# Moving the weight requests of two heads and the new tokens' score products to other steps of the attention stage

**Trace summary.** How to read it: one execution, slowest core, us unless ns; L and a number is a source line. 1 busy time by engine, 2 the same in 40 slices (tenths; PEclk the granted TensorE clock), 3 DMA queues, 4 the chain that set the end, 5 groups by cost and what they waited for, 6 DMA issues and landing times.

```text
span 1546.8 us, 26412 instructions; the slowest of 8 cores (1534.8 to 1546.8 us)
## 1 busy us (share of the span) xinstructions
PE 1433.9 (93%) x8887; PEld 766.6 (50%) x8887; DVE 826.5 (53%) x1537; ACT 582.7 (38%) x1273; POOL 296.2 (19%) x360
## 2 busy tenths in 40 slices
PE   5999996999649999998999999999999999999997
PEld 3445553565435544444555554554554454454443
DVE  2124435666664465555343436547656656656776
ACT  4554344565304556665222214430120121121564
POOL 2111214253362344453000001100000000000111
PEclk9999998999969999999999999999999999999999
DMA  9552242431372224113512033549999999930122
GB/s 217 129 103 83 96 84 51 75 74 40 71 148 78 65 63 106 35 36 90 123 41 42 1 80 124 107 86 191 153 168 181 159 167 184 160 91 33 57 81 82
DMA packets 60186, 152.91 MB, mean 99 GB/s; under 512 B 14164, under 2 KB 35801, under 8 KB 54936
## 3 DMA queue, kind: packets, MB, share of 16 engines
q0 software_dynamic: 8352, 43.52, 17.7%
q10 hardware_dynamic: 1540, 44.00, 14.4%
q1 hardware_dynamic: 50164, 63.71, 14.0%
HBM read 173.70 MB, written 65.01 MB: 154 GB/s over the span
## 4 chain that ended last, share of the span: by engine, by line
PE 80%; DMA 7%; issue 4%; DVE 3%; ACT 3%; SPq 2%; POOL 1%; DVEq 0%; ACTq 0%; POOLq 0%
PE psum L288 73%; DMA smk<-ks 1%; DMA xu<-x 1%; DMA lscr<-stT 1%; PE psum L636 1%; SPq L1925 1%; ACT x2T L1276 1%; DMA xr<-x 1%; PE psum L816 1%; DMA ml<-lscr 1%; PE psum L689 1%; PE psum L723 1%; PE psum L763 1%; ACT jk L1266 1%; DVE sc L1363 0%
## 5 line engine op out<-in xcount | busy, mean ns | idle before, releaser
L288 PE MATMUL psum<-wm,rT 128*128 128x512 bf16 (+1 forms) x1088 | 240.6, 380 | 0.1
L288 PE MATMUL psum<-h2T,wm 128*128 128x411 bf16 (+1 forms) x1280 | 224.3, 337 | 1.1 <-ACT h2T L1232 1.1
L1609 DVE TENSOR_TENSOR xb<-psum,xb 128x512 f32<-128x512 f32 (+1 forms) x272 | 185.7, 689 | 45.0 <-DVE xb L1609 26.3
L1255 ACT ACTIVATE rl<-psum 128x411 f32<-128x411 f32 (+1 forms) x160 | 82.0, 513 | 317.5 <-PE psum L288 317.4
L288 PE MATMUL psum<-wr,hT 128*128 128x512 bf16 x768 | 186.9, 391 | 0.5 <-DVE rt L1675 0.5
L288 PEld LDWEIGHTS psum<-h2T,wm 128*128 128x128 bf16 x1280 | 123.9, 97 | 101.0 <-issue 3.7
L288 PEld LDWEIGHTS psum<-wm,rT 128*128 128x128 bf16 (+1 forms) x1088 | 104.5, 97 | 127.5 <-issue 5.5
L1618 DVE TENSOR_TENSOR rT<-psum,rl 128x411 bf16<-128x411 f32 (+1 forms) x160 | 93.6, 586 | 132.1 <-ACT rl L1255 132.1
L288 PE MATMUL psum<-hT,wqk 128*128 128x512 bf16 x640 | 154.1, 386 | 2.6 <-ACT q0T L1085 2.6
L288 PE MATMUL psum<-hT,t1w 128*128 128x411 bf16 (+1 forms) x640 | 119.2, 339 | 0.0
L288 PEld LDWEIGHTS psum<-wr,hT 128*128 128x128 bf16 x768 | 72.6, 101 | 79.9 <-issue 9.2
(11 more groups left out here) (212 smaller groups left out, 1973.4 us busy)
## 6 DMA issues: line engine op xcount, KB each, us to landing
ks<-ck ACTq DMA_DIRECT2D x16, 1023.5 KB, 29.6
vs<-cv ACTq DMA_DIRECT2D x16, 1023.5 KB, 25.2
wm<-w_up POOLq DMA_DIRECT2D x8, 1024.0 KB, 30.9
wm<-w_dn POOLq DMA_DIRECT2D x8, 1024.0 KB, 24.9
y<-xb SPq DMA_DIRECT2D x16, 512.0 KB, 2.6
kt<-rk SPq DMA_DIRECT2D x17, 432.0 KB, 3.2
xr<-x SPq DMA_DIRECT2D x14, 512.0 KB, 3.7
wr<-w_ret POOLq DMA_DIRECT2D x6, 1024.0 KB, 13.2
```

The lines of the kernel that those rows point to most:

```text
L288: ins = T.matmul(out, lhsT=l, rhs=r, start=(i == 0), stop=(i == n - 1))
L1255: A.activation(out=rl[nu % 4][:, 0:w], in_=ps[:, nu % 4, 0:w], func=AF.Relu).then_inc(*act_up("rl", j, fi, bi))
L1609: V.tensor_tensor(out=xv, in0=ps[0:rows, bank_of["dn", j, t, hf], :], in1=xv, op=ALU.add).then_inc(*dve_dn("dadd", j, t, hf))
```

**Old kernel.**

| what | value |
|---|---|
| three runs | 1543.98, 1645.4, 1677.6 us; median 1645.4 |
| profiled execution, its time | 1547.88 us |
| its span (slowest core) | 1546.8 us, cores 1534.8 to 1546.8 |
| TensorE busy | 1433.9 us, 93% |
| VectorE, ScalarE, GpSimd busy | 826.5, 582.7, 296.2 us |
| TensorE in the chain that ended last | 80%; DMA 7%, issue 4% |
| attention steps | about 190 to 472 us |

**Reference program.**

```python
h = rms_norm(x, ln1)
rq, rk, rv, rg, aq, ak, av, gr, ga = jnp.split(h @ w_in_l, split_idx, axis=-1)
...
# prompt: banded attention in strided streams, group g, all four heads
s = jnp.einsum('bdnihe,bdnche->bdnhic', qs, kk) * (E ** -0.5) + b_full
m = jnp.max(s, axis=-1, keepdims=True)
p = jnp.exp(s - m)
den = jnp.sum(p, axis=-1, keepdims=True)
o = jnp.einsum('bdnhic,bdnche->bdnihe', p, vv) / jnp.swapaxes(den, 3, 4)
...
# new tokens: 127 gathered rows of the cache and the new row, per group and head
kf = jnp.concatenate([k_buf.astype(jnp.float32), k_new], axis=1)
kg = jnp.take(kf, jnp.maximum(idx, 0), axis=1)
s = jnp.einsum('bthe,btjhe->bthj', q, kg) * (q.shape[-1] ** -0.5) + bias[None, None]
...
alpha = jax.nn.softmax(jnp.stack(lses, axis=0), axis=0)  # over the three groups
att_out = jnp.sum(alpha[..., None] * jnp.stack(outs, axis=0), axis=0)
...
```

**Modification.** The third head's weights are requested at step 26 instead of 20, the fourth's at step 45 instead of 35. The new tokens' products of head h stand at steps 20h+13, 16 and 19 (24, 27 and 30 for the first head) instead of 20h+28, 34 and 40; their loads are issued four steps ahead instead of six, and the sum stands two steps behind instead of one. The small projections of a head (the new tokens' queries and keys, and the last keys of the prompt) change their order, so that the new tokens' come first.

```diff
@@ -409,7 +409,7 @@
     LEAD = 6
-    NEW_AT = [20 * h + 28 + 6 * g for h in range(4) for g in range(3)]
+    NEW_AT = [20 * h + (24 if h == 0 else 13) + 3 * g for h in range(4) for g in range(3)]
     EXTRA = [[] for _ in range(NIT)]
@@ -419,7 +419,7 @@
     for h in range(4):
-        for i, it in enumerate((("kc1", h), ("smA", h), ("kc0", h), ("smQ", h))):
+        for i, it in enumerate((("smA", h), ("smQ", h), ("kc1", h), ("kc0", h))):
             EXTRA[20 * h + (16 + i if h == 0 else 3 + 3 * i)].append(it)
@@ -1485,7 +1485,7 @@
             for n in range(12):
-                if s == NEW_AT[n] + 1:
+                if s == NEW_AT[n] + 2:
                     dve_new_scores(n)
@@ -1777,10 +1777,10 @@
-            if s == 20:
-                pool.wait_ge(*at("g", "smQ", 0))
+            if s == 26:
+                pool.wait_ge(*at("g", "kc0", 0))
                 load_head(2)
-            if s == 35:
+            if s == 45:
                 pool.wait_ge(*at("g", *qk_item(39)))
                 load_head(3)
@@ -2003,7 +2003,7 @@
             for n in range(12):
-                if s == NEW_AT[n] - 6:
+                if s == NEW_AT[n] - 4:
                     sp_new_first(n)
```

**Estimate beforehand.** TensorE was taken to bound the kernel nearly everywhere, waiting in two places of the attention. 12 + 13 - 2 = 23 us off the profiled 1547.88 gave 1525 us, range 1505 to 1546.

**Effect.** The edit hardly moved the run time (-0.26%).

The changed kernel takes 1542.16 us (median of 20 runs) against 1546.51 us of the kernel before (20 runs): a ratio of 0.9974, 95% interval 0.9965 to 0.9984. It is faster by 0.26%, some 4 us, where 23 us were forecast. The median of 1645.4 us told ahead came from three runs of which two were disturbed; comparisons here leave such runs out.

A forecast was written before the change was run, and what follows sets the result against it.

The forecast's parts named there:

- the first head's statistics: Turn from head one to two: with the third head's weights requested six steps later, the 14.11 us transfer takes about 1.8; 12 us gained.
- the tail: Last head's values, GpSimd setting the pace: three products of 1.27, 1.25, 1.26 us and 9.28 us of idling go; 13 us gained.
- the deduction of 1 to 2 us: Attention: products in full stretches, loads four steps ahead, fourth head's weights perhaps meeting second head's statistics; 1 to 2 us off the gain.
- strongest way to the other side: Fourth head's request slows second head's statistics, 12 us; products hold GpSimd's queue some 5 us in each of three heads; 1552 us.
- less competition: Behind the tail: with the last head's products and cache load gone, the retention weights land with less competition; no separate size given.

**Why the prediction was wrong.**

The forecast was 1525 us: 12 us from the first head's statistics, 13 us from the tail, and 1 to 2 us off for products in fuller stretches and a late request. The kernel took 1542.16 us, inside the stated range of 1505 to 1546 us, and a change within 2% was held the likeliest; what failed is the size of the gain. All stretches here are read on TensorE, from the start of one of its instructions to the start of another, as means of eight cores of one profiled execution.

**The main cause** of the small gain is the step that failed: the deduction of 1 to 2 us for the products' new place and the late request. It was 11.4 us, all of it between the factors of the first and the second head, which took 58.6 us before and 70.0 us after. The forecast named both of its parts, and as its strongest way to the other side priced them at 12 us for one transfer and some 5 us in each of three heads; in its sum they stood at 1 to 2 us. They are these.

- *The fourth head's weights met the second head's statistics.* Requested at step 45 in program order, they went out at 290.96 us on the slowest core, 2 us behind the start of the statistics; the last read back then took 7.27 us there (on the mean of the eight cores 6.5 us, 2.1 before), VectorE's merge waited for it, and TensorE 6.57 us for the copy behind the merge. The second head's way from statistics to factors took 26.9 us for 21.4. With that request alone put back to step 35 it took 19.9 us. Over all kernels that ran, the three with the late request had 26.8 to 27.8 us there and the four with the early one 19.9 to 21.4 us. The Trainium skill, page "DMA: Bandwidth & Descriptors", section "Queues, rings and completion order", says that each DMA engine goes round among the queues that have work, a packet at a time. The trace agrees in direction: the last small read on SyncE's queue went from 2.1 to 6.5 us on the mean beside 1,280 KB on GpSimd's; no run here shows the order of the packets.
- *GpSimd's in-order program held the multiplications behind the products.* Its idling for the new tokens' cache rows grew from 23.5 to 84.6 us on the slowest cores; 27.7 us of that lie ahead of the first head's factors, where it had nothing else to multiply, and by the trace held nothing up. A load issued four steps ahead was too late: one issued at 252.16 us landed 11.49 us later, after GpSimd had idled 8.13 us, and TensorE waited 3.27 us for the tile behind it. From the first head's factors to the second head's statistics it took 43.1 us for 37.2, and with the products left out and the loads unchanged 38.5 us. The three kernels with the products at the new place had 43.1 to 44.3 us there, the other four 37.2 to 39.1 us. A longer lead alone would not have made these loads earlier: by the kernel's text a load waits until its buffer is free, that is for the sum of the product two before it, and with three steps between products and the sum two steps behind its product that comes just four steps ahead. A third buffer or wider steps were not tried. In the third and fourth heads GpSimd idles as well, up to 8.24 us at a time on the slowest core, but the stretches there grew by 1.0 us in sum: GpSimd had run far enough ahead. That last reason was read from the trace, not tried.

**The first head: mechanism right, size off.** The forecast took the whole 14.11 us transfer, less 1.8 us, off the chain: 12 us. The way from the first head's statistics to its factors shrank by 6.5 us (29.6 to 23.1), and moving the third head's request alone to step 26 gave 6.0 us. Two things were wrong with 12. The row was from the slowest core, and the worst hit: the eight cores had 2.95 to 14.11 us there, 6.0 on the mean. And TensorE has work in hand while the transfer runs; its own wait was 5.8 to 11.4 us, 7.3 on the mean, and that is all there was to win, with some clock behind it. With that request alone moved, 1.5 us of it were left.

**The tail: right in sum, by two errors.** The products between the multiplications and the idling before the last went as forecast, and gave more: from the fourth head's factors to the last values it took 26.1 us for 42.1, 16.0 us less. The idling of 9.28 us had been read on one core and was the shortest of the eight; their mean was 11.9 us, which with three products of 1.27 us makes 15.7. But the retention weights did not land with less competition, as the forecast had it at no cost. Requested at the same place as before, the last of them took 28.2 us to land for 27.6 on the mean, and TensorE, now early, waited 2.5 us and ran at a lower clock behind it: from the last values to the first retention scores it took 14.7 us for 11.6. With other weights in that one block it took 11.0 us. Net 12.9 us against 13 forecast is luck.

**The sum**, in the forecast's terms: 6.5 + 12.9 - 11.4 is 8.0 us, less 2.6 us in the stretches that no term speaks of, 5.4 us at the end of the attention, and 4 us in the time. With the request put back, the products left out and the one block on other weights, the kernel took 1525.71 us, ratio 0.9876 (0.9816 to 0.9936), clear of the changed kernel's 0.9974: these three losses are where the rest of the gain went. That it comes so near to 1525 us is in part chance: the first head gave 6.2 us of it instead of 12, the tail and the way to the retention 16.6 instead of 13. And that kernel leaves out work and computes one block with other weights; no run here reaches this time with all the work done. For the two parts of the main cause and for the tail, the sizes rest on these stretches in the traces; of these single runs only that without products and that with other weights has an interval below 1, and none is clearly apart from the changed kernel by its time.

**What to carry to other kernels.**

A transfer that is moved away from one critical exchange lands beside another: list what else is on the DMA engines at its new place, on every head, before any gain is booked. On an engine that runs in order, a product that waits for a load holds all that stands behind it, so a load's lead is to be set by its landing time with the traffic of its new place, not by that of the old, and its buffers must come free early enough for that lead. And what a slow transfer costs is the wait of the engine that sets the end, read on several cores, not the length of the transfer on the slowest one.

**What was not expected of the hardware.**

The same transfer of 32 KB took 2.95 to 14.11 us on the eight cores of one execution, all at the same place in the same program beside the third head's weights, and 1.82 to 3.33 us one head later: which of the small transfers of an exchange is hit differs from core to core (core 6 had 3.11 us there but 7.08 us for ml, core 2 had 14.11 and 1.66 us). In the profiled executions of the seven kernels the slowest core lay 5.6 to 10.9 us above the mean of the eight, and a mean gain of 9.0 us (the third head's weights alone) left a time that is not parted from no change.
